# Five steps at the stages' borders placed anew, and the next fronts spread over eight parts

**Profiler page.** The page is one execution under the profiler, slowest core; times in us unless marked ns, Lnnn a source line. Parts: engine busy times, 40 slices in busy tenths (PEclk is TensorE's granted clock), DMA queues, the critical chain, the costliest instruction groups (busy, mean ns, idle before and its releaser), DMA issues. The chain is left out here.

```text
span 936.6 us, 19617 instructions; the slowest of 8 cores (927.1 to 936.6 us)
## 1 busy us (share of the span) xinstructions
PE 840.6 (90%) x8006; PEld 765.8 (82%) x8006; DVE 550.8 (59%) x1087; ACT 392.2 (42%) x752; POOL 192.8 (21%) x399
## 2 busy tenths in 40 slices
PE   5899999898568997898999999999997999999995
PEld 4899988797526545787888888899997999999994
DVE  6833487476565404767854543448685866666444
ACT  5421444433314133556633323537454644444440
POOL 4411123031230241444245544000000200000001
PEclk9999999898859997899999999999999799999997
DMA  6514333233240102222121112324555355555551
GB/s 162 146 43 148 109 109 123 91 132 89 67 106 1 38 19 55 62 61 53 33 56 33 33 32 62 112 91 152 164 165 174 114 180 178 181 182 170 187 163 45
DMA packets 58541, 96.38 MB, mean 103 GB/s; under 512 B 27570, under 2 KB 34450, under 8 KB 58324
## 3 DMA queue, kind: packets, MB, share of 16 engines
q1 hardware_dynamic: 58068, 94.07, 33.0%
q0 software_dynamic: 384, 1.07, 0.5%
HBM read 81.86 MB, written 12.47 MB: 101 GB/s over the span
## 5 line engine op out<-in xcount | busy, mean ns | idle before, releaser
L87 PE MATMUL pr_u_ps<-pr_h_hi,pr_whi 128*128 128x258 f32 x456 | 135.0, 296 | 8.2 <-DVE pr_wlo L1148 6.3
L87 PE MATMUL fi_b<-en_h_hi,en_whi 128*128 128x256 f32 x448 | 131.7, 294 | 6.4 <-DVE en_h_lo L2551 5.4
L197 DVE TENSOR_TENSOR en_wlo<-spare,en_whi 128x1024 fp32r<-128x1024 f32 (+1 forms) x100 | 119.3, 1198 | 18.8 <-ACT en_whi L192 14.3
L87 PE MATMUL fi_b<-en_h_hi,en_wlo 128*128 128x256 f32 x448 | 130.0, 290 | 0.0
L87 PE MATMUL fi_b<-en_h_lo,en_whi 128*128 128x256 f32 x448 | 130.0, 290 | 0.0
L87 PE MATMUL pr_u_ps<-pr_h_lo,pr_whi 128*128 128x258 f32 x456 | 129.9, 285 | 0.0
L87 PE MATMUL pr_u_ps<-pr_h_hi,pr_wlo 128*128 128x258 f32 x456 | 129.8, 285 | 0.0
L192 ACT ACTIVATE en_whi<-spare 128x1024 fp32r<-128x1024 f32 (+1 forms) x100 | 102.8, 1031 | 21.6 <-PE fi_b L87 21.5
L87 PEld LDWEIGHTS pr_u_ps<-pr_h_hi,pr_whi 128*128 128x128 f32 x456 | 87.6, 192 | 11.3 <-DVE pr_wlo L1148 5.4
L87 PEld LDWEIGHTS fi_b<-en_h_hi,en_whi 128*128 128x128 f32 x448 | 89.9, 201 | 7.6 <-issue 6.9
L87 PEld LDWEIGHTS fi_b<-en_h_hi,en_wlo 128*128 128x128 f32 x448 | 90.2, 201 | 0.0
(11 more groups left out here) (349 smaller groups left out, 1932.1 us busy)
## 6 DMA issues: line engine op xcount, KB each, us to landing
spare<-w_rest SPq DMA_DIRECT2D x92, 512.0 KB, 3.8
pr_w<-w_in SPq DMA_DIRECT2D x21, 512.0 KB, 5.4
uT<-branches SPq DMA_DIRECT2D x9, 512.0 KB, 3.1
pp_work<-xT SPq DMA_DIRECT2D x16, 258.0 KB, 4.2
blocks_a<-rf_abk SPq DMA_DIRECT2D x12, 256.0 KB, 2.2
spare<-w_rest SPq DMA_DIRECT2D x8, 384.0 KB, 4.0
blocks_a<-rw_abk SPq DMA_DIRECT2D x8, 256.0 KB, 2.4
rf_abk<-uT SPq DMA_DIRECT2D x13, 128.0 KB, 2.5
```

The lines of the kernel that those rows point to most:

```text
L87: mm = pe.matmul(out, w[a](k), x[b](k), start=start and k == 0 and part == 0, stop=stop and k == kt - 1 and part == 2)
L197: dve.tensor_tensor(self.w_lo[j % RING][:, 0:kt, :], w_s[j % RING][:, 0:kt * P].rearrange("p (k n) -> p k n", k=kt), self.w_hi[j % RING][: ...
```

**Old kernel.**

| what | us |
|---|---|
| time, median of 3 | 932.68 (932.64 to 936.41) |
| the profiled execution, its own time | 938.96 |
| its span on the slowest core | 936.6 |
| PE busy | 840.6 (90%) |
| DVE busy | 550.8 (59%) |
| ACT busy | 392.2 (42%) |
| POOL busy | 192.8 (21%) |
| last product of `project` ends, first score begins | 247, 262.9 |
| the recurrence's border, first matmul after it | 351.7 |
| its first iteration: level tables issued by SP | 351.69 to 354.27 |
| k, v, r issued, then up_own | 354.31 to 356.94, 356.99 |
| DVE's first level masks begin | 355.85 |

**Task.**

```
u = rms_norm(x, ln_mix_pre) @ w_in
# attention
q = apply_rope(rms_norm(q, q_gain)); k = apply_rope(rms_norm(k, k_gain))
o = softmax(q @ k.T * HEAD_DIM ** -0.5) @ v
# recurrence, both directions; one step:
sa = einsum('bhvk,bhk->bhv', S, a_t)
S = S * w_t + sa * b_t + v_t * k_t
y = einsum('bhvk,bhk->bhv', S, r_t)
# the bonus, "masked sum"
k_bonus = 0.5 * (k_dir[0] + k_dir[1])
bonus = sum(r * k_bonus * r_k, per head) * v
out = (norm(y) + bonus) * g
```

**Modification.**

- Rope: the chain of the queries, the second load of the tables and the last part of the keys stand one product earlier.
- The constant rows (`q_rows`, `k_rows`) are issued on ScalarE's queue at the head of the attention instead of on SyncE's; SyncE waits for them before it goes on to the second group's heads. Their zeroing into the low parts goes from GpSimd to ScalarE.
- The projections' load at the head of the recurrence: `up_own` first, then k, r and v, all of it ahead of the level tables instead of behind them.
- The masked sum: `sumrb` of TensorE goes from place 10 to 12, `bonus` of VectorE from place 11 to 13, `xb` and `xk` one place earlier.
- The next fronts' steps: from two in each of parts 0, 1, 3, 4 and one in 2 and 5, to one or two in each of the eight parts. Steps 1 and 3 of a front hold products and masks (of the first kind of rounds step 1 alone), step 4 the store and reload.

```diff
--- before.py
+++ after.py
@@ -594,7 +594,7 @@
     units = lambda names: [names] * PAIRS
     dve_prep = Steps(sem("dve_prep"), units(
         ["kkraw", "cum", "mid", "end", "centre", "before", "kfac", "clamp", "invert", "spread", "kk", "kb", "rb", "kka",
-         "xr", "xa", "bonus", "xb", "xk"]))
+         "xr", "xa", "xb", "xk", "bonus"]))
     act_prep = Steps(sem("act_prep"), units(["sig", "square", "al", "norm", "g", "er", "vt", "ea", "eb"]))
     pool_prep = Steps(sem("pool_prep"), units(["kdir"]))
     pe_prep = Steps(sem("pe_prep"), units(["xw", "xa", "sumsq", "xg", "turnn", "turnv", "sumrb"]))
@@ -610,8 +610,8 @@
             sp.dma_start(tile, uT[block][:, PRE:N]).then_inc(loaded, 16)
 
     def sync_start(sp):
+        sp.dma_start(up_s, at["up_own"][0]).then_inc(up_in, 16)
         load(sp, 0)
-        sp.dma_start(up_s, at["up_own"][0]).then_inc(up_in, 16)
 
     def sync_place(sp, u, place):
         if place == 9 and u + 1 < PAIRS:
@@ -748,16 +748,16 @@
             done(dve.scalar_tensor_tensor(out=out("a"), in0=twice(kk_s), scalar=-1.0, in1=each(ea_s),
                                           op0=ALU.mult, op1=ALU.mult), "xa")
         if place == 11:
-            pe_did("sumrb")
-            dve.wait_ge(v_in, loaded)
-            done(dve.tensor_tensor(bonus_s[:, p, :], PR[1], v_s, ALU.mult), "bonus")
-        if place == 12:
             act_did("eb")
             mine("kka")
             done(dve.scalar_tensor_tensor(out=out("b"), in0=each(al_s), scalar=0.5, in1=each(eb_s),
                                           op0=ALU.mult, op1=ALU.mult), "xb")
+        if place == 12:
+            done(dve.tensor_tensor(out("k"), each(kd_s), each(eb_s), ALU.mult), "xk")
         if place == 13:
-            done(dve.tensor_tensor(out("k"), each(kd_s), each(eb_s), ALU.mult), "xk")
+            pe_did("sumrb")
+            dve.wait_ge(v_in, loaded)
+            done(dve.tensor_tensor(bonus_s[:, p, :], PR[1], v_s, ALU.mult), "bonus")
         if place == 14:
 
             dve.wait_ge(exps_done, 2 * u + 2)
@@ -805,7 +805,7 @@
             for t in halves:
                 mm = pe.transpose(PR[0][:, t], v_s[:, t], id_s[:, :])
             done(mm, "turnv")
-        if place == 10:
+        if place == 12:
             dve_did("rb")
             act_did("vt")
             done(pe.matmul(PR[1], hs_s[:, :], sq_s, start=True, stop=True), "sumrb")
@@ -1007,12 +1007,12 @@
         START, BESIDE = products_to(B_RV[0]) + NB, 9
         AFTER = (0, 2, 2, 4, 5, 6, 7, 7, 8, 8, 8, 8, 8, 8)
 
-        K_AT, Q_AT, Q_OUT = products_to(B_K) + 1, products_to(B_K) + 15, START + 3 * BESIDE + 1
-        ROPE = {products_to(B_RV[0]): [("load", 0)], K_AT + 16: [("load", 1)]}
+        K_AT, Q_AT, Q_OUT = products_to(B_K) + 1, products_to(B_K) + 14, START + 3 * BESIDE + 1
+        ROPE = {products_to(B_RV[0]): [("load", 0)], K_AT + 15: [("load", 1)]}
         CHAIN = {0: ("square",), 2: ("sum",), 3: ("root",), 4: ("spread",), 6: ("turn", 0), 7: ("scale", 0), 8: ("turn", 1),
                  9: ("scale", 1), 10: ("rotate",)}
         LAST = {0: ("swap", 0), 1: ("add", 0), 2: ("swap", 1), 3: ("add", 1)}
-        for u, (n0, n1) in enumerate(((K_AT, K_AT + 12), (Q_AT, Q_OUT))):
+        for u, (n0, n1) in enumerate(((K_AT, K_AT + 11), (Q_AT, Q_OUT))):
             for n, steps in ((n0, CHAIN), (n1, LAST)):
                 for after, (what, *g) in steps.items():
                     ROPE.setdefault(n + after, []).append((what, u, *g))
@@ -1328,8 +1328,7 @@
                     if u:
                         sp.dma_start(kx[u][0:HD, :], k_att[HD:P, :]).then_inc(heads_in[u], 16)
                     else:
-                        for tile, rows in ((qu_s, "q_rows"), (ku_s, "k_rows")):
-                            sp.dma_start(tile[HD:P, :], at[rows]).then_inc(rows_in, 16)
+                        sp.wait_ge(rows_in, 32)
                 for i in range(2):
                     sp.wait_ge(const.u_stored[i], stored_by(max(b for b in STORED if b % 2 == i)))
                 sp.dma_start(gd_s, uT[B_GD][:, PRE:N]).then_inc(lora_in, 16)
@@ -1346,10 +1345,6 @@
             @block.gpsimd
             def _(pool):
 
-                pool.wait_ge(rows_in, 32)
-                for tile, rows in ((q_lo, qu_s), (k_lo, ku_s)):
-                    pool.tensor_scalar(tile[HD:P, :], rows[HD:P, :], 0.0, None, ALU.mult).then_inc(low_rows_set, 1)
-                pool.wait_ge(low_rows_set, 2)
                 for u in U2:
                     pool.dma_start(va[u][:, :, HD:P], at["valid"].rearrange("p (t n) -> p t n", t=NT)).then_inc(va_set, 16)
 
@@ -1357,6 +1352,9 @@
 
             @block.scalar
             def _(act):
+                for tile, rows in ((qu_s, "q_rows"), (ku_s, "k_rows")):
+                    act.dma_start(tile[HD:P, :], at[rows]).then_inc(rows_in, 16)
+
                 def attend(what, u, *i):
                     if what == "high" and u == 0:
                         act.activation(k_hi[0][0:HD, :], kx[0][0:HD, :], ACT.Copy).then_inc(hi_ready, 1)
@@ -1364,10 +1362,12 @@
                         act.activation(q_hi[0][0:HD, :], qx[0][0:HD, :], ACT.Copy).then_inc(hi_ready, 1)
                     if what == "high" and u == 1:
 
+                        act.wait_ge(rows_in, 32)
+                        for tile, rows in ((q_lo, qu_s), (k_lo, ku_s)):
+                            act.activation(tile[HD:P, :], rows[HD:P, :], ACT.Copy, scale=0.0).then_inc(low_rows_set, 1)
                         act.wait_ge(heads_in[1], 48)
                         for tile, lora in ((wd_own, wd_s), (ad_own, ad_s)):
                             act.activation(tile, lora[:, PRE:N], ACT.Copy).then_inc(lora_kept, 1)
-                        act.wait_ge(rows_in, 32)
                         act.wait_ge(lora_kept, 2)
                         for tile, x in ((k_hi[1], ku_s), (q_hi[1], qu_s)):
                             act.activation(tile, x, ACT.Copy).then_inc(hi_ready, 1)
@@ -1671,7 +1671,7 @@
     PARTS = [(n, part) for n in range(LEVELS) for part in (("T", "X", "Z") if n < END else ("T", "end"))]
 
     SCANS = [[(0, 0)], [(0, 1)], [(0, 2), (0, 3)], [(0, 4), (0, 5)], [(1, 0)], [(1, 1)], [(1, 2), (1, 3)], [(1, 4), (1, 5)]]
-    FRONTS = [[(0, 0), (0, 1)], [(0, 2), (0, 3)], [(0, 4)], [(1, 0), (1, 1)], [(1, 2), (1, 3)], [(1, 4)], [], []]
+    FRONTS = [[(0, 0)], [(0, 1)], [(0, 2)], [(0, 3)], [(0, 4), (1, 0)], [(1, 1), (1, 2)], [(1, 3)], [(1, 4)]]
 
     def walk(front, solve, turn, level, scan, prepare, prepared, end=lambda place: None):
 
@@ -1902,6 +1902,7 @@
 
                 @block.sync
                 def _(sp):
+                    prep.sync_start(sp)
                     for d in D2:
                         for q in map(half, R2):
                             sp.dma_start(level_s[q, d, :, :], at["levels"][d, 0:END, q, q].rearrange("l p n -> p l n"))\
@@ -1919,7 +1920,6 @@
                             for j in range(RING):
                                 en.load(sp, j, KD, w_s, at["w_rest"])
 
-                    prep.sync_start(sp)
                     def level(m, n, part):
                         if (n, part) == PARTS[4] and m + 1 < NM:
                             send_solution(sp, m + 1, len(STEPS) - 1)
```

**Estimate beforehand.** The prediction took TensorE (90% busy) to bound the kernel, with a gap on it at each stage's start; terms -2.3, -3, -2, +2, 0 and 0 summed to -5.3 us, giving 927.4 us, range 921.5 to 933.

**Effect.** The edit cost 1.1% of the run time.

| | before | after |
|---|---|---|
| time, median of 5 | 932.68 | 944.38 |
| lowest | 931.16 | 940.76 |
| ratio, 95% interval | | 1.0107 (1.007 to 1.0145) |
| profiled execution | 938.96 | 944.23 |
| span of the slowest core | 936.6 | 942.4 |

The kernel is slower by about 1%. In some executions of every kernel one die runs at a lower clock and takes longer: the medians take these in, the ratios compare the others. Between the two profiled executions the middle core lost 1 us and the spread between the cores grew. The page after, slowest core (7): span, busy time, and in 40 slices the granted clock and the DMA share.

What follows compares the result with a forecast made beforehand.

Steps and rivals of the forecast that it cites:

- border moves: All changes except the fronts' spreading: constant rows -2.3 us, up_own first -3, rope 0, masked sum 0; together -5.3 us.
- the later blocks: Own rounds: second front's blocks leave about 4 us later in each pair, slack gone at two or three turns: +2 us.
- The strongest way to the other side: Later blocks starve TensorE 4 us at each pair's four late turns, tables' delay eats the recurrence head's gain: about 938 us.
- The head of the recurrence: up_own issued first ends TensorE's 4.4 us wait, but level tables queue behind it and the projections: -3 us.
- the masked sum's later place: The masked sum standing two places later was expected to change nothing: 0 us.
- The head of the attention: TensorE waits 15.9 us for VectorE's constant-row copy; ScalarE's queue issues the rows about 2 us earlier: -2.3 us.
- Rope: One product earlier: TensorE waits some 3 us longer for rotated keys, regains the 3.1 us last-add wait: 0 us.
- The masks spread: Fronts' masks spread out, VectorE waits less, part of TensorE's 6.1 us wait for the spread norm goes: -2 us.

**Why the prediction was wrong.**

**The forecast was 927.4 us with a range to 933; the kernel took 944.38 us against 932.68, a ratio of 1.0107 (1.007 to 1.0145).** The main cause is that spreading the fronts (the steps that make the blocks of a later pair: products, masks, store, reload) moved the second front's store by two parts, to the end of each pair and behind the fetch of the stage's last inputs. Its blocks must go through DRAM, GpSimd's solve and DRAM again before TensorE's turn at the end of the next pair. With the old placing of the fronts and all border moves the kernel ran at 0.9951 (0.9922 to 0.9981) of the time before; the kernel before with only the fronts spread ran at 1.0168 (1.014 to 1.0195). With the first front spread and the second at its old place it ran at 0.9936 (0.9885 to 0.9987).

**The step that failed: the later blocks, taken as +2 us.** The prediction saw the mechanism: blocks about 4 us late, their slack used up at two or three turns. Its rows show 2.2 us of slack (GpSimd's step ended at 509.75, TensorE used it at 511.92). It sized it wrongly, three times over: the spread fronts, taken as -2 for the masks and +2 for the late blocks, cost 12.3 us of the recurrence.

- The place. The prediction took the delay in the middle of the own rounds, where it is about 4 us. At the last store it is 4.9 to 8.9 us: this went out 5.5 us ahead of TensorE's turn on all cores before, and after from 0.6 us ahead of it to 3.4 us behind it.
- The queue. The prediction did not look at what else SyncE issues in the eighth part. The fetch of 1024 KB stands in that part's scan, ahead of the fronts; before, it was issued behind the last reload. The last store's landing grew from 2.5 us on every core to 4.6 to 8.6 us. With the fetch issued one step later it was 2.5 us again on the four even cores, which then waited 0.2 us or less at the turn, and the ratio fell to 1.006 (1.0028 to 1.0092); with the store one part earlier, ahead of the fetch, it was 1.0024 (1.0004 to 1.0044). The Trainium skill (DMA: Bandwidth & Descriptors, Queues, rings and completion order) states that on each DMA engine the descriptors of a queue are consumed in ring order. By that rule a store issued 0.9 us behind a transfer of 1024 KB waits for it; the trace agrees, with 8.5 us on core 1.
- The clock. A wait of TensorE was priced at its length. At the last turn the cores waited 2.7 to 8.4 us, 5.8 on average. On four cores, with waits of 5.3 to 6.5 us, the clock level of 0.50 (1.2 GHz) stayed until 16 us behind the turn; on core 7 the work from that turn to the last stage took 55.5 us instead of 49.0. On the other four, two of them with waits of 8.1 and 8.4 us, the clock was back at 1.00 within 5 us, and that work took 48.2 to 50.5 us. With 2.6 us of transposes put into the wait the clock stayed at 1.00 on three of the four cores read, but that kernel's ratio, 1.0027 (0.998 to 1.0075), is too wide to price it.

Together, as means of the eight cores: the recurrence took 291.9 us against 279.6 with the fronts back, 12.3 us more. The waits for GpSimd's step at the turns were 8.0 us against 0.4, which is 7.6 of them; the work from the last turn to the last stage took 52.6 us against 48.2, which is 4.4 more and goes with the lower clock. 0.3 us is left over.

**The strongest way to the other side** was put as waits of 4 us at each of four late turns and no gain at the recurrence's head, 938 us. Its own terms give more: 932.7, plus 16, less the 2.3 of the attention and the 2 of the masks, is 944.4 us. The direction was that; but the waits stood mostly at one turn, were up to 8.4 us long, and had a price behind them, so that the added-up figure meets the measured time is luck.

**The slowest core.** The prediction worked on one core's trace. The waits at turns summed to 3.0 us on core 6 and 12.9 on core 7 (whose last turn had 6.5 of them), to 3.8 to 5.8 on cores 0, 2 and 4. But the longest waits do not pick the slowest core: core 3 waited 13.0 us and spans 933.9 us, core 4 waited 5.8 us and spans 940.5, with the clock at 0.50 until 16 us behind its last turn and projections longer by 5 us. Nor is the loss one of the slowest core alone. With only the fronts spread the middle core took 941.8 us against 929.0; the 1 us between the profiled executions (934.0 and 935.0) understates it, as the one before had some 4 us in its last stage that no other kernel's had.

**The border moves, taken as -5.3 us together: right in sum.** With the fronts back they gave 0.9951 (0.9922 to 0.9981), some 4.6 us of 935.7.

- The head of the recurrence, -3 us: about as forecast. TensorE's wait of 4.4 us for `up_own` (weights of the recurrence's projections) went, one of 2.5 us for the masks behind the late tables came (the slowest core's traces), and the first pair took 25.2 us against 28.8 (medians of the cores, fronts back). The recurrence as a whole was shorter by only 1.3 us in the median, 2.4 in the mean. One of the lost microseconds stands in the periods from the third turn to the fifth, 0.5 us more each on every core; whether the masked sum's later place, taken as 0 us, does that was not tried.
- The head of the attention, -2.3 us: only in part. The rows could leave 1.4 us earlier, not 2. TensorE's wait fell by 0.6 to 2.4 us on the odd cores, and on three of the four even ones it grew by 0.8 or 0.9 us, since the rows, now issued at the same moment as the heads, delay the heads. The wait then ends on ScalarE's copy of these, which started 3.1 to 3.3 us after the heads' issue before, and after it 6.1 to 6.8 us on the odd and 8.3 to 8.8 us on the even cores. A term that the prediction had not: VectorE's copy of the second rows took 0.69 us instead of 1.53, with GpSimd's zeroing no longer beside it. The whole stage took 100.1 to 102.7 us in the kernels with the rows moved (the one with transposes aside) and 101.3 and 102.6 in the two without, so a gain of the stage is not shown.
- Rope, 0 us: the two waits did change places, 1.3 to 3.9 us for the rotated keys and 3.1 to 0.2 us for the last add. The whole stage took 227.9 to 231.3 us in the six kernels with rope earlier and 231.6 and 231.9 us in the two without (medians of the cores), so it may be a gain, though one of the six, at 231.3, shows none. Around the longer wait the granted clock was lower (0.82 against 0.93 on the average core, 140 to 170 us), at the stage's end it was higher (0.99 against 0.95, 205 to 247 us). That was not tried by itself.

**The masks spread, -2 us:** the wait for the spread norm did fall, from 6.1 to 2.6 us, but waits for VectorE's level masks of the third level (0.7 to 3.2 us) took part of it back; the kernel with the first front spread and the second at its old place differs from that with all fronts back (0.9936 and 0.9951) by less than the two intervals can tell.

**Left open:** why the odd cores' last stores go out and land later than the even cores' with the fetch out of the way (landing in 3.7 to 4.4 us on three odd cores, 2.5 on the even ones, fetch one step later), and why the clock comes back within 5 us behind some waits and after 16 us or more behind others. No run was made for either.

**What to carry to other kernels.**

When a step of a chain moves in a program's order, look at every engine's queue that it passes, above all the DMA queue: what did it overtake, and what is now issued ahead of it? Write down for each turn of such a chain when its input is ready and when it is used, on every core and for the last pass too; slack in one middle pass says little on the last. And give a wait of some microseconds on TensorE a range of prices and not its length alone: the clock behind it can stand at half for longer than the wait was, and a shorter wait can leave more of that than a longer one. When reading it, take the stretch from the wait's own end on each core, not from one fixed time for all.

**What the runs showed of the hardware.**

- At the last turn of the recurrence a store of 256 KB from SBUF to DRAM took 2.5 us to land on all eight cores with no load ahead of it, and 4.6 to 8.6 us when it was issued 0.9 to 1.9 us behind a load of 1024 KB on the same queue.
- Two transfers of 256 KB each were issued on ScalarE's queue at the same moment as two of 128 KB on SyncE's: the copy that waits for the small ones started 6.1 to 6.8 us after their issue on the odd cores and 8.3 to 8.8 us on the even ones, where it had started after 3.1 to 3.3 us with the large ones issued 1.4 us behind on the same queue.
- VectorE's cast of 64x1024 float32 values took 1.53 us while a GpSimd instruction of 3.27 us ran beside it, and 0.69 us with none beside it, on all eight cores.
- The granted clock fell to 0.50 within waits of 5.3 to 6.5 us and stayed there until 16 us behind them, while TensorE was busy (14.1 of the first 15 us on core 7); with waits of 8.1 and 8.4 us on two other cores it was back at 1.00 after 4.6 and 3.9 us. With the fetch issued later, waits of 3.4 us on two cores left it at 0.50 for 16 and 24 us.
